# A decoder layer with a routed mixture of experts: list building shared with ScalarE, gates of the first two blocks summed on chip, two loads moved

### Which function is being tuned?

```python
h = rms_norm(x); proj = h @ w_in            # q, k, v of four mixers, and 4 x 1024 branch gates
merged = sum_b(sigmoid(gate_b) * (mixer_b @ w_branch[b]))
x = x + merged @ w_out
h2 = rms_norm(x)
grp = argmax(h2 @ w_rg + b_rg)              # 1 of 4 groups
top_p, top_e = top_k(softmax(e_in), 2)      # 2 of 8 experts in the group
gate = p_grp * top_p / sum(top_p)
pos = pstart[expert] + rank_in_expert       # slot of each (token, choice); experts padded to blocks of 128
slot_tok[pos] = token
for each block of 128 slots, with its expert e:
    gu = h2[slot_tok] @ w_up[e]; y = (silu(g) * u) @ w_down[e]
out[token] += y[pos] * gate
```

### What was edited?

Four things are changed. The bias lines come after the gates of k = 1. The branch weights of steps 2 to 7 are fetched by GpSimd, and SyncE's queue of gate blocks has no wait for them. The masks of blocks 2 and 3 are built by ScalarE as relu(1 - |slot - position|), in other tiles, while VectorE keeps those of blocks 0 and 1. The gates are split into three bf16 parts, and TensorE sums those of blocks 0 and 1 through their masks; the first trip of ScalarE and of GpSimd is written out ahead of the loop, scales by these sums, and scatters by the token numbers found on chip. The two empty scatters that primed the loop are gone.

```diff
-                if k == 0:
+                if k == 1:
                     pe.wait_ge(small_loaded, 32)
...
             for n in range(4, NP):
                 k, j = divmod(n, NB)
-                if j == 0 and k + 1 < KC:
-                    sp.wait_ge(multiplied, n)
-                    load_wb(k + 1)
                 sp.wait_ge(gated, n - 3)
                 load_gate(n)
...
+            for k in range(2, KC):
+                pool.wait_ge(multiplied, NB * (k - 1))
+                pool.dma_start(wb[k % 2].raw[:, :], a["w_br"][k]).then_inc(wb_late[k % 2], 16)
...
# VectorE
+            for b in (2, 3):
+                step(dve.tensor_scalar(far[b], posf[:, :, :], -float(b * P), None, ALU.add))
...
+            gates = entry[:, :, :, 1].bitcast(F32)
+            for m in range(3):
+                step(dve.tensor_copy(gate_part[:, :, :, m], gates if m == 0 else gate_rest[:, :, :]))
+                if m < 2:
+                    step(dve.tensor_tensor(gate_rest[:, :, :], gates if m == 0 else gate_rest[:, :, :],
+                                           gate_part[:, :, :, m], ALU.subtract))
+            marks["gates"] = done[0]
+            number_tokens(2)
...
             low_in_route(IN_ROUTE[0])
-            low_in_route(IN_ROUTE[1])
             x_lo(0, 0)
-            low_in_route(IN_ROUTE[2])
-            find_next(2)
-            low_in_route(IN_ROUTE[3])
-            number_tokens(2)
-            find_next(3)
+            for p in IN_ROUTE[1:]:
+                low_in_route(p)
+            dve.wait_ge(gates_summed, 2)
+            dve.tensor_reduce(gate_found[:, :].unsqueeze(2), gates_at, AX, ALU.add).then_inc(gates_ready, 1)
...
# GpSimd
+            rows_ahead(0, 0, 0)
+            scatter(0, 0, found[:, 0:1])
+            rows_ahead(1, 1, 0)
+            next_list(1, 1, 0)
+            scatter(1, 1, found[:, 1:2])
             pool.wait_ge(planned, 1)
             n = trips(pool)
-            with pool.Fori(0, n) as it:
+            with pool.Fori(1, n) as it:
...
# ScalarE
+            def find(b):
+                for k in range(2):
+                    for t in range(NT):
+                        act.activation(at_spot[b][k][:, t, :], spot[:, :], ACT.Abs, scale=-1.0,
+                                       bias=far[b][:, k, t:t + 1]).then_inc(measured, 1)
+                for k in range(2):
+                    act.wait_ge(measured, (b - 2) * 2 * NT + (k + 1) * NT)
+                    last = act.activation(at_spot[b][k], at_spot[b][k], ACT.Relu, scale=-1.0, bias=1.0)
+                last.then_inc(spotted, 1)
+            find(2)
             act.preload_act_table_set("silu_and_others")
...
             def scale(b, s, it, last_down):
-                act.wait_ge(ids_o_loaded[s], it * 16 + 16)
-                act.wait_ge(scattered[s], it * 16 + 16)
+                if isinstance(it, int):
+                    act.wait_ge(gates_ready, 1)
+                    act.wait_ge(ids_summed, FOUND)
+                    gates = gate_found[:, s:s + 1]
...
             x_hi(0, 0)
+            act.wait_ge(gates_summed, 2)
+            find(3)
             x_hi(1, 1)
...
# TensorE
+            def sum_gates(b):
+                for k in range(2):
+                    for t in range(NT):
+                        last = pe.matmul(gates_at[:, b, :], at_spot[b][k][:, t, :], gate_part[:, k, t, :],
+                                         start=(k == 0 and t == 0), stop=(k == 1 and t == NT - 1))
+                last.then_inc(gates_summed, 1)
...
             def between(j):
-                if j == 0:
-                    sum_ids(2)
...
+            sum_ids(2)
             keep_busy(6)
+            pe.wait_ge(planned, 1)
+            pe.wait_ge(d, marks["gates"])
+            for b in range(2):
+                sum_gates(b)
             turn_x(0, 0, 16)
             keep_busy(5)
+            pe.wait_ge(ids_ready, 3)
             up(0, 0, FIRST, FIRST, between)
```

More of the change, by code:

```diff
@@ L1142, in mix @@
         wb_loaded = [sem(f"mg_wb_loaded{s}") for s in range(2)]
+        wb_late = [sem(f"mg_wb_late{s}") for s in range(2)]
         wb_high = sem("mg_wb_high")
@@ L1340, in wb_hi @@
             def wb_hi(k):
-                act.wait_ge(wb_loaded[k % 2], 16 * (k // 2 + 1))
-                if k >= 2:
-                    act.wait_ge(multiplied, NB * (k - 1))
+                if k < 2:
+                    act.wait_ge(wb_loaded[k], 16)
+                else:
+                    act.wait_ge(wb_late[k % 2], 16 * (k // 2))
                 act.activation(wb[k % 2].high[:, :], wb[k % 2].raw[:, :], ACT.Copy).then_inc(wb_high, 1)
@@ L1833, in route_and_experts @@
         found = sb("rt_found", [P, FOUND], I32)
+        gate_part = sb("rt_gate_part", [P, 2, NT, 3], BF16)
+        gate_found = sb("rt_gate_found", [P, 2])
         pos = sb("rt_pos", [P, 2, NT], I32)
@@ L1871, in route_and_experts @@
         slot = xa[1][:, 768:1024].rearrange("p (t e) -> p t e", t=NT)
-        at_spot = [xa[0][:, k * HALF:(k + 1) * HALF].bitcast(BF16).rearrange("p (t s) -> p t s", t=NT) for k in range(2)]
+        spots = lambda ap: ap.bitcast(BF16).rearrange("p (t s) -> p t s", t=NT)
+        of_tile = lambda tile: [spots(tile[:, k * HALF:(k + 1) * HALF]) for k in range(2)]
+        at_spot = {0: of_tile(xa[0]), 1: of_tile(xa[1]), 2: [spots(gl[:, :]), spots(act_[:, :])], 3: of_tile(xa[1])}
+        ids_at = {0: ids_ps[:, 0, :], 1: ids_ps[:, 1, :], 2: upp[:, 0:2], 3: ids_ps[:, 3, :]}
+        far = {b: goh[:, (b - 2) * 4:(b - 2) * 4 + 4, :].rearrange("p t g -> p (t g)")[:, 0:2 * NT].rearrange("p (k t) -> p k t", k=2) for b in (2, 3)}
+        gate_rest = shifted
+        gates_at = ap_[:, 1, 0:6].rearrange("p (b n) -> p b n", b=2)
         cmp = xa[1][:, 512:768].rearrange("p (e t) -> p e t", e=EXPERTS)
@@ L1884, in route_and_experts @@
         ids_ready = sem("rt_ids_ready")
+        measured = sem("rt_measured")
+        spotted = sem("rt_spotted")
+        gates_summed = sem("rt_gates_summed")
+        gates_ready = sem("rt_gates_ready")
         row_made = sem("rt_row_made")
@@ L1905, in route_and_experts @@
         last_made = sem("ex_last_made")
-        nobody = sem("ex_nobody")
         block = c.enter_context(nc.Block())
@@ L2010, in _ @@
             step(dve.tensor_reduce(posf[:, :, :].unsqueeze(3), prod, AX, ALU.add))
+            for b in (2, 3):
+                step(dve.tensor_scalar(far[b], posf[:, :, :], -float(b * P), None, ALU.add))
+            marks["far"] = done[0]
             def find(b, positions):
                 for k in range(2):
-                    step(dve.tensor_tensor(at_spot[k], spot[:, :].unsqueeze(1).to_broadcast([P, NT, P]),
+                    step(dve.tensor_tensor(at_spot[b][k], spot[:, :].unsqueeze(1).to_broadcast([P, NT, P]),
                                            positions[:, k, :].unsqueeze(2).to_broadcast([P, NT, P]), ALU.is_equal))
@@ L2021, in number_tokens @@
                 dve.wait_ge(ids_summed, b + 1)
-                dve.tensor_scalar(found[:, b:b + 1], ids_ps[:, b, 0:1], ids_ps[:, b, 1:2], float(T), ALU.add,
+                dve.tensor_scalar(found[:, b:b + 1], ids_at[b][:, 0:1], ids_at[b][:, 1:2], float(T), ALU.add,
                                   ALU.add).then_inc(ids_ready, 1)
@@ L2147, in _ @@
                 pool.memset(tile[:, :], 0.0).then_inc(cleared, 1)
-            pool.memset(ids_o[1][:, :], T).then_inc(nobody, 1)
             rows = dict(bounds_check=T - 1, oob_is_err=False)
@@ L2158, in gather, with scatter @@
                                         bass.IndirectOffsetOnAxis(ap=ids_x[s][:, 0:1], axis=0), **rows).then_inc(gathered[s], 16)
-            def scatter(b, s):
+            def scatter(b, s, ids=None):
                 pool.wait_ge(scaled, b + 2)
                 pool.sem_inc(wait_carrier, 1)
-                pool.indirect_dma_start(out[:, :], bass.IndirectOffsetOnAxis(ap=ids_o[s][:, 0:1], axis=0),
-                                        xa[s][:, :], None, compute_op=ALU.add, **rows).then_inc(scattered[s], 16)
+                pool.indirect_dma_start(out[:, :], bass.IndirectOffsetOnAxis(
+                    ap=ids_o[s][:, 0:1] if ids is None else ids, axis=0), xa[s][:, :], None, compute_op=ALU.add, **rows).then_inc(scattered[s], 16)
             def gather_found(b):
@@ L2194, in _, with rows_ahead, next_list @@
             pool.wait_ge(placed, 16 * 2 * NT)
-            load_ids(ids_o[0], 0, ids_o_loaded[0])
             load_ids(ids_x[0], 4, ids_x_loaded[0])
[L2197 to L2200, removed]
+            def rows_ahead(b, s, it):
+                pool.wait_ge(x_turned, b + 3)
+                pool.sem_inc(wait_carrier, 1)
+                gather(s, it * 16 + 16)
+                pool.wait_ge(gathered[1 - s], it * 16 + 32 + 16 * s)
+                pool.sem_inc(wait_carrier, 1)
+                load_ids(ids_x[1 - s], b + 5, ids_x_loaded[1 - s])
+            def next_list(b, s, it):
+                pool.wait_ge(scattered[1 - s], it * 16 + 16 * s)
```

(57 more changed lines are left out.)

### What does the profiler show before the change?

One profiled execution on the slowest core, in us unless ns is written; L12 is line 12 of the kernel. 1 busy time (PEld: TensorE's weight loads), 2 busy tenths in 40 slices (PEclk: granted clock), 3 DMA queues, 4 the chain that ended last, 5 costly groups with the idle time before them and its releaser, 6 DMA issues. The chain is left out here.

```text
span 1803.3 us, 25241 instructions
## 1 busy us (share of the span) xinstructions
PE 1706.3 (95%) x8639; PEld 1405.0 (78%) x8639; DVE 1269.5 (70%) x1697; ACT 860.2 (48%) x1035; POOL 350.7 (19%) x292
## 2 busy tenths in 40 slices
PE   7999999899999998899999999688999999999995
PEld 5887778687888877799986778556888888888774
DVE  4023678799999608777647853497888888888884
ACT  6115542211111214567851011346777777777773
POOL 3111122232222210100000000165222222222221
PEclk9999999899999998999999999889999999999998
DMA  5236233332222437346605644488999999999992
GB/s 194 97 112 171 80 130 117 134 118 93 94 94 93 124 98 170 83 106 132 153 13 210 246 152 176 190 298 299 376 369 372 358 363 352 351 356 353 366 354 76
DMA packets 110578, 361.72 MB, mean 201 GB/s; under 512 B 18731, under 2 KB 22827, under 8 KB 110496
## 3 DMA queue, kind: packets, MB, share of 16 engines
q1 hardware_dynamic: 97508, 342.52, 54.8%
q0 software_dynamic: 12992, 18.14, 4.2%
HBM read 315.51 MB, written 63.96 MB: 210 GB/s over the span
## 5 line engine op out<-in xcount | busy, mean ns | idle before, releaser
L1793 DVE TENSOR_TENSOR ex_wl<-ex_raw,ex_wh 128x2048 fp32r<-128x2048 f32 x192 | 436.9, 2289 | 86.4 <-ACT ex_wh L1789 84.6
L1789 ACT ACTIVATE ex_wh<-ex_raw 128x2048 fp32r<-128x2048 f32 x192 | 367.2, 1915 | 99.7 <-PE ex_upp L2384 37.0
L83 PE MATMUL gs_banks<-hT_hi,gs_wh 128*128 128x512 f32 x512 | 200.7, 392 | 0.0
L84 PE MATMUL gs_banks<-hT_lo,gs_wh 128*128 128x512 f32 x512 | 200.1, 391 | 0.0
L85 PE MATMUL gs_banks<-hT_hi,gs_wl 128*128 128x512 f32 x512 | 199.9, 390 | 0.0
L802 ACT ACTIVATE gs_wh<-gs_raw 128x1024 fp32r<-128x1024 f32 x30 | 31.8, 1061 | 259.9 <-PE gs_banks L85 259.9
L866 DVE MATCH_REPLACE8 selm<-sg_top,selm 128x512 f32<-128x512 f32 (+5 forms) x160 | 139.0, 877 | 0.0
L862 DVE MAX8 sg_top<-selm 128x8 f32<-128x512 f32 (+5 forms) x160 | 134.2, 881 | 0.0
L1643 PE MATMUL at_ops<-at_v,at_pT 128*128 128x65 f32 (+1 forms) x984 | 125.5, 270 | 1.0 <-DMA at_v<-vtok 1.0
L1643 PEld LDWEIGHTS at_ops<-at_v,at_pT 128*128 128x128 f32 x984 | 120.8, 193 | 2.1 <-DMA at_v<-vtok 1.4
L746 POOL TENSOR_TENSOR gs_wl<-gs_raw,gs_wh 128x1024 fp32r<-128x1024 f32 x30 | 73.1, 2437 | 245.4 <-ACT gs_wh L802 245.4
(11 more groups left out here) (336 smaller groups left out, 3687.3 us busy)
## 6 DMA issues: line engine op xcount, KB each, us to landing
ex_raw<-in_w_expert_up SPq DMA_DIRECT2D x128, 1024.0 KB
ex_raw<-in_w_expert_down SPq DMA_DIRECT2D x64, 1024.0 KB
gs_raw<-in_w_gate SPq DMA_DIRECT2D x32, 512.0 KB, 3.4
gatesT<-sg_go SPq DMA_DIRECT2D x32, 512.0 KB, 2.6
selm<-gatesT SPq DMA_DIRECT2D x32, 512.0 KB, 6.3
at_qk<-qkh SPq DMA_DIRECT2D x52, 256.0 KB
at_qk<-qkl SPq DMA_DIRECT2D x44, 256.0 KB
gs_raw<-in_w_qk SPq DMA_DIRECT2D x17, 512.0 KB, 4.9
```

The lines of the kernel that those rows point to most:

```text
L83: pe.matmul(out, a_hi, b_hi, start=(k == 0), stop=False)
L84: pe.matmul(out, a_hi, b_lo, start=False, stop=False)
L1789: act.activation(ring.wh[r][:, :, :], ring.raw[slot][:, :, :], ACT.Copy).then_inc(ring.w_high, 1)
L1793: dve.tensor_tensor(ring.wl[r][:, :, :], ring.raw[slot][:, :, :], ring.wh[r][:, :, :].bitcast(F32), ALU.subtract).then_inc(ring.w_low, 1)
```

### What were the times without the change?

| what | value |
|---|---|
| time, median of 3 runs | 1799.78 us (1796.22 to 1802.88) |
| profiled execution: time, span | 1804.91 us, 1803.3 us |
| TensorE busy | 1706.3 us (95%) |
| VectorE, ScalarE, GpSimd busy | 1269.5, 860.2, 350.7 us |
| start of the branch-gate stage, end of its last gate matmul | 321.8, 672.4 us |
| merge stage | about 949 to 1043 us |
| routing, from its first instruction to the first expert matmul | 1158.6 to 1185.2 us |

### What was expected?

TensorE, busy in 95% of the span, was taken to set the order nearly everywhere. Gains of 5 + 3 + 2.5 + 8.5 less 4 us given back make 15 us, so about 1785 us, between 1776 and 1793.

### Faster or slower?

The kernel now needs 1.1% less time.

| | before | changed |
|---|---|---|
| time, median | 1798.1 us (4 runs, 1796.22 to 1802.88) | 1780.36 us (4 runs, 1775.84 to 1782.14) |
| ratio | | 0.9886, 95% interval 0.9863 to 0.9908 |
| profiled execution: time, span | 1804.91, 1803.3 us | 1779.01, 1777.4 us |
| TensorE busy | 1706.3 us (95%) | 1700.1 us (96%) |

The medians are 17.7 us apart; the ratio, which isn't the quotient of these two medians, stands for 20.5 us, with its interval for 16.5 to 24.6 us. The two profiled executions are 25.9 us apart, because that of the kernel before was 6.8 us above its own median; so the traces are read stage by stage, and the experiments settle what each part is worth.

What follows compares the result with a forecast made beforehand.

Steps and rivals of the forecast that it cites:

- Bias lines behind the first gates: Start of the branch-gate stage: gates begin about 8 us earlier, partly lost waiting for the next weights; 5 us gained.
- Merge: In the merge, gate blocks no longer queue behind the branch weights, so VectorE and TensorE wait less; 3 us gained.
- Routing: In the routing, VectorE loses two masks of 2.5 us each, against some 32 tiny gate matmuls; 2.5 us gained.
- First trip: First expert trip: gates summed on chip remove the wait for the DRAM list and slow matmuls behind it; 8.5 us gained.
- Given back by the weight transfers: In the experts, the stall had let the weight ring fill; with less lead TensorE loses more; 4 us taken back.
- The way to the other side: ScalarE's 34 extra instructions and gate sums delay the first block some 10 us, weight transfers return all the stall; about 1803 us.

### Why was the prediction right in its range, and which term was wrong?

The forecast was 1785 us (1776 to 1793), 15 us faster than the 1799.78 us known then; measured were 1780.36 us against 1798.1 us, 17.7 us. By the ratio it is 20.5 us. The main cause of the gain is idle time of TensorE taken out at two places: in the merge, where SyncE no longer stands at a wait with gate blocks behind it (8.6 us), and in the first expert trip, where ScalarE no longer waits for the list from DRAM (8.7 us there; with a wait for the list put back alone the kernel was 3.4 us slower, as later transfers take part back). That the total came so near is in part luck: the merge was set 5.6 us too low, and the two traces, which are 25.9 us apart and not 17.7, show nothing of the 4 us taken back.

**Bias lines behind the first gates: 5 us forecast, confirmed.** The gates of k = 1 start 7.4 us earlier, and the weights of k = 2 take part of it back with a wait of 0.92 us, as forecast. Matmuls at the 1.2 GHz level, which the forecast left out here, stand on both sides: eleven gate matmuls, 0.43 us apart, behind the lines before, and eight behind the wait of 0.92 us now. The last gate matmul comes 5.4 us earlier, the merge 4.0 us. With the lines put back ahead of the gates, beside the branch weights back on SyncE's queue, the kernel took 1793.86 us instead of 1789.3, 4.6 us more. Moved alone in the kernel before, they gave 10 us in the measured times, of which the trace shows 5.25 at this place. In that pair of traces, 9.0 us apart, another 1.6 us are a stretch at half the granted clock in the output projection, which the trace of the kernel before has and no other of the eight, and 2.2 us are shorter waits in the last blocks; why these differ is open.

**Merge: 3 us forecast; this is the term that was wrong.** The forecast read 5.6 us of TensorE waiting for VectorE, which waited 13.5 us for gate blocks, and counted half of it. With the branch weights put back on SyncE's queue the kernel took 1789.3 us, ratio 0.9934 against 0.9886, which is 8.6 us, and the merge 92.7 instead of 84.2 us. Two things were missed. All the waits had one source, a queue that stood still at each step (at one of them it issued nothing from 955.7 to 965.0 us), so all of them went, not half: the gaps of TensorE sum to 6.2 us, 5.6 of them the forecast's own figure. And behind the gap of 2.26 us the matmuls ran at the 1.2 GHz level, at 0.43 us apart instead of 0.23. From 972.8 to 980 us the granted clock was 0.77, and 7.2 x 0.23 gives 1.7 us that no row of waits contains. The same effect had been counted in the first trip and was forgotten here. Together these are 7.9 of the 9.1 us between the two traces; the other 1.2 us weren't followed.

The Trainium skill, page "DMA: Bandwidth & Descriptors", says under "Anatomy of one DMA — SWDGE (gpsimd) path" that the DMA engines don't wait on semaphores and that any such wait happens on the issuing sequencer. The 9 us in which SyncE issued no gate block agree. Under "Rules for kernel authors" the same page says that spreading DMAs over engines gives no bandwidth and saves only issue time. Here it saved above all something else, a wait: the bytes are the same, SyncE's issue of one load of branch weights took 0.33 us, and the merge is 8.5 us shorter.

**Routing: 2.5 us forecast, 2.1 us in the traces** (44.6 against 46.8 us from the router's last row of matmuls to the turning of block 0's activations). The first expert matmul comes 1.5 us later, and from there to that turning it takes 13.3 us instead of 16.9: the pauses of 0.48 and 0.91 us for VectorE's masks between the first products are gone, as forecast. The 32 gate matmuls took 1.04 us. No run isolates this part.

**First trip: 8.5 us forecast, 8.7 us in the traces** (one block in 18.16 instead of 26.90 us).

**Given back by the weight transfers: 4 us forecast; the mechanism is shown, its size between the two kernels isn't.** With the wait for the list put back, the first trip grew by 9.95 us and the profiled span only by 3.7 us, so 6.2 us came back: the 5.4 us of waits in the late blocks were gone. With a sixth of the weight bytes of each block of the loop left out as well, a stall of 7.5 us cost 6.7 us, and the late waits were gone with and without it. The stall is a time in which the ring of weights fills, and without it the late waits come two blocks sooner. Between the two profiled executions of before and after, however, nothing shows as given back: the kernel before, too, had 3.5 us of waits in its late blocks and 4.5 us ahead of the last turning of activations, 8.0 us despite its stall, and the changed kernel has 5.4 and 2.5 us, 7.9 us. The kernel with the wait put back had only 1.3 us. Why it and the kernel before differ is open. What the changed kernel does lose is 0.07 us in each block, 18.17 against 18.11 us, nearly 2 us over the 29 blocks behind the first trip. All six traces of kernels with its routing have this, those with lighter loads too, so it isn't the transfers; its cause wasn't followed. Routing, first trip and give-back together were forecast at 2.5 + 8.5 - 4 = 7 us; with the bias lines and the branch weights both back in their old places the kernel was 8.5 us faster than before (ratio 0.9953, 0.9933 to 0.9974).

**The way to the other side didn't come.** It was that ScalarE's extra instructions and the gate sums delay the first block by some 10 us and that the transfers take back all of the stall. ScalarE has 36 more instructions, not 34 (18 for each of two blocks). Its masks of block 2 (2.44 us for eight instructions, twice) lie in its idle time, and those of block 3 end before the next rows are turned; the first expert matmul comes 31.3 us after the router's last row of matmuls, against 29.8 us, 1.5 us later and not 10.

### What carries over to other kernels?

Look at a queue that one engine's program feeds: a wait in it for one transfer holds up every transfer behind it. Count all the gaps at the end of the chain and the slow matmuls behind the long ones: here these were 7.9 of 9.1 us, where half of the gaps had been forecast. Where transfers run at a share near 1.0 in the stage behind, a removed stall can be worth less than its length, because it was filling the buffers: here one of 9.95 us cost 3.7 us. To measure how much less, put the stall back once with full and once with lighter transfers.

### What did the runs show of the hardware?

Small matmuls after a pause are dear mostly by the clock: the four bias-line matmuls took 2.71 us after 5.99 us of idle, at the lower clock, and 1.45 us right behind the gates.

The length of a gap alone didn't say whether the 1.2 GHz level followed. In the merge it followed gaps of 2.14, 2.26, 2.48 and 3.62 us but not one of 2.08 us; the gap of 1.96 us behind the merge, which all eight traces have, it followed in one of them; and in the gate stage it followed a gap of 0.92 us, ahead of which TensorE had done only the four small matmuls.

A core streaming weights beside its other traffic moved 353 to 366 GB/s in stretches of 100 us and more of the changed kernel's expert stages, at a DMA share of 0.98 to 1.02, and 314 to 315 GB/s at a share of 0.92 to 0.93 when it asked for less and TensorE never waited. The lighter loads leave out 1 MB in 18.17 us, 58 GB/s, so full loads ask for some 372 GB/s (an estimate from these figures), very little more than what was moved. So a few microseconds of lead decided whether late gaps came (5.4 us over the late blocks) or not.
